# Moving five steps in the issue order of a hybrid DeltaNet and attention block

## What was changed

On ScalarE and VectorE the gate of z moves one tile earlier in the scan. The clearing of the first state moves behind the projection loop. The two high parts of q and k are made side by side (this alters only the first pair). In the attention the output gate of the second half moves ahead of the third row maximum, and on TensorE the fourth score product moves ahead of the transposes of the values.

```diff
@@ ScalarE, scan
                 for t in range(NT):
-                    if 0 < t <= PAIRS:
-                        z_exp(t - 1)
+                    if t < PAIRS:
+                        z_exp(t)
                     if t:
                         o_norms(t - 1)
                     if t % 2:
                         spill(halves_in(t)[0])
-                    if 0 < t <= PAIRS:
-                        z_sigmoid(t - 1)
+                    if t < PAIRS:
+                        z_sigmoid(t)
                     if t % 2 == 0:
                         spill(halves_in(t)[0])
@@ VectorE, before the projection loop
-                nc.vector.memset(state[:, 0], 0.0).then_inc(s_done, 1)
                 dve.wait_ge(kk_stored[0], 64)
...
                 s_dec = state[:, 2]
+                nc.vector.memset(state[:, 0], 0.0).then_inc(s_done, 1)
@@ VectorE, scan
                 for t in range(NT):
                     chunk(t, 0)
-                    if 0 < t <= PAIRS:
-                        z_plus(t - 1)
+                    if t < PAIRS:
+                        z_plus(t)
                     if t == 4:
                         split_lo(dve, N_G + 4, (N_G + 4) % 2)
                     if t:
                         o_scale(t - 1)
                     chunk(t, 1)
-                    if 0 < t <= PAIRS:
-                        z_gate(t - 1)
+                    if t < PAIRS:
+                        z_gate(t)
@@ ScalarE, attention
-                def high_part(p, n):
+                def high_parts(p):
                     for hh in range(2):
                         if p:
                             act.wait_ge(score_mm[hh], SLOTS * p)
-                    dst, src = ((q_hi, fq), (k_hi, fk))[n]
-                    act.wait_ge(f_normed, 2 * p + n + 1)
-                    nc.scalar.activation(dst, src, ACT.Copy).then_inc(qk_hi, 1)
+                    for n, (dst, src) in enumerate(((q_hi, fq), (k_hi, fk))):
+                        act.wait_ge(f_normed, 2 * p + n + 1)
+                        nc.scalar.activation(dst, src, ACT.Copy).then_inc(qk_hi, 1)
...
                 sigmoid(0, gate[:, :])
-                high_part(0, 0)
+                high_parts(0)
                 sigmoid(1, gate_b1)
                 split_up_hi(1)
-                high_part(0, 1)
                 store_m(0)
...
-                            high_part(p + 1, 0)
-                            high_part(p + 1, 1)
+                            high_parts(p + 1)
@@ VectorE, attention
                         low_part(p, 0)
                         low_part(p, 1)
+                        if p:
+                            out_gate(p - 1, 1)
                         row_max(p, 2)
                         row_max(p, 3)
...
                         row_max(p, 5 + 2 * v)
                         if v == 0 and p:
-                            out_gate(p - 1, 1)
                             add_squares(2 * p - 1)
@@ TensorE, attention
                     max_scores(p, 2)
+                    max_scores(p, 3)
                     turn_values(p, 0)
-                    fill(1)
-                    max_scores(p, 3)
-                    fill(5)
+                    fill(6)
                     turn_max(p, 0)
```

## The program it belongs to

```python
h = rmsnorm(x); proj = h @ w_in            # 1024 tokens, width 1024
y_a = gated_deltanet(qkv, z, b, a)         # 8 heads of 64, chunks of 64 in sequence
#   u = w - k_cum @ state; o = q_g @ state + a_qk @ u
#   state = state * g_last + k_tail^T @ u;  y = rmsnorm(o) * silu(z)
y_b = forgetting_attention(q, k, v, z, f)  # causal softmax with forget gate, 8 heads
#   y = rmsnorm(softmax(qk^T/8 + c_t - c_s) @ v) * silu(z)
gates = sigmoid(gate_logit + gate_b)
merged = g_a * (y_a @ w_up_gdn) + g_b * (y_b @ w_up_fox)
out = rmsnorm(x + merged @ w_out)
```

## Where the time went without the edit

| | |
|---|---|
| profiled execution's own time, span of its profile | 970.34 us, 968.5 us |
| busy: TensorE, VectorE, ScalarE | 931.1, 611.1, 447.2 us |
| mean granted TensorE clock | 0.995 |
| granted clock, 355.7 to 360 us | 0.62 |
| TensorE wait, scan, through-product (L1137) | 2.1 us in 2 |
| TensorE wait, row-maximum scores (L2185) | 6.1 us in 12 |
| TensorE wait, transpose of the maxima (L2202) | 5.2 us in 4 |
| TensorE wait, up-product (L2128) | 0.8 us and 0.4 us |

### Its profile

How to read it: one execution, slowest core, us unless ns; L and a number is a source line. 1 busy time by engine, 2 the same in 40 slices (tenths; PEclk the granted TensorE clock), 3 DMA queues, 4 the chain that set the end, 5 groups by cost and what they waited for, 6 DMA issues and landing times.

```text
span 968.5 us, 16052 instructions
## 1 busy us (share of the span) xinstructions
PE 931.1 (96%) x6484; PEld 704.3 (73%) x6484; DVE 611.1 (63%) x981; ACT 447.2 (46%) x778; POOL 19.7 (2%) x28
## 2 busy tenths in 40 slices
PE   4999999999999999999989999999999999999997
PEld 3778787788888867676765666666666888888886
DVE  7387568799999824464486676775773424236252
ACT  7465654532443315532646536456454533334131
POOL 1000002020000000000000000000000000000000
PEclk9999999999999999999999999999999999999999
DMA  8111351249323482322553325226123331223062
GB/s 250 38 47 45 94 174 47 67 167 203 92 85 109 149 234 66 100 69 88 136 180 88 109 99 153 78 85 166 33 66 109 130 109 55 87 109 109 23 202 80
DMA packets 115746, 104.89 MB, mean 108 GB/s; under 512 B 34193, under 2 KB 95761, under 8 KB 115289
## 3 DMA queue, kind: packets, MB, share of 16 engines
q1 hardware_dynamic: 104008, 80.27, 29.8%
q10 hardware_dynamic: 10512, 19.40, 5.5%
q0 software_dynamic: 1152, 4.19, 1.5%
HBM read 76.84 MB, written 27.00 MB: 107 GB/s over the span
## 4 chain that ended last, share of the span: by engine, by line
PE 43%; DVE 5%; issue 2%; ACT 1%; DVEq 0%; ACTq 0%
PE pj L2117 6%; PE pj L2119 5%; PE pj L2118 5%; PE pc L2248 3%; PE pa L2216 2%; PE pa L2185 1%; PE pj L2128 1%; DVE pa L1899 1%; PE pj L2130 1%; PE pj L2129 1%; DVE qk L1849 1%; PE pb L2274 1%; PE pb L2263 1%; PE pc L2383 1%; PE pc L2382 1%
## 5 line engine op out<-in xcount | busy, mean ns | idle before, releaser
L144 PE MATMUL pj<-h_hi,w_hi 128*128 128x512 f32 x504 | 204.1, 405 | 1.4 <-ACT xc L641 0.9
L145 PE MATMUL pj<-h_lo,w_hi 128*128 128x512 f32 x504 | 197.3, 391 | 0.0
L146 PE MATMUL pj<-h_hi,w_lo 128*128 128x512 f32 x504 | 197.0, 391 | 0.0
L144 PEld LDWEIGHTS pj<-h_hi,w_hi 128*128 128x128 f32 x504 | 94.7, 188 | 24.9 <-issue 2.4
L146 PEld LDWEIGHTS pj<-h_hi,w_lo 128*128 128x128 f32 x504 | 94.9, 188 | 20.5
L145 PEld LDWEIGHTS pj<-h_lo,w_hi 128*128 128x128 f32 x504 | 95.0, 188 | 18.1 <-issue 0.2
L2117 PE MATMUL pj<-h_hi,w_hi 128*128 128x512 f32 x248 | 102.0, 411 | 0.3 <-PEq L315 0.3
L2119 PE MATMUL pj<-h_hi,w_lo 128*128 128x512 f32 x248 | 96.9, 391 | 0.0
L2118 PE MATMUL pj<-h_lo,w_hi 128*128 128x512 f32 x248 | 96.7, 390 | 0.0
L641 ACT ACTIVATE xc<-pj 128x512 f32<-128x512 f32 x40 | 24.0, 600 | 106.9 <-PE pj L146 106.4
L2117 PEld LDWEIGHTS pj<-h_hi,w_hi 128*128 128x128 f32 x248 | 46.5, 188 | 19.2 <-issue 9.9
(11 more groups left out here) (355 smaller groups left out, 1838.8 us busy)
## 6 DMA issues: line engine op xcount, KB each, us to landing
w_raw<-in_w_in SPq DMA_DIRECT2D x48, 512.0 KB, 4.5
fox_scratch<-xc ACTq DMA_DIRECT2D x40, 256.0 KB, 3.0
qkv<-in_x SPq DMA_DIRECT2D x8, 512.0 KB, 6.8
fa<-rows_scratch POOLq DMA_DIRECT2D x8, 512.0 KB, 5.0
rv<-fr_scratch SPq DMA_DIRECT2D x16, 256.0 KB, 4.3
ma<-m_scratch SPq DMA_DIRECT2D x8, 512.0 KB, 4.1
rv<-in_w_out SPq DMA_DIRECT2D x8, 512.0 KB, 3.7
w_raw<-in_x SPq DMA_DIRECT2D x8, 512.0 KB, 5.0
```

Source lines behind the costliest of these rows:

```text
L144: nc.tensor.matmul(o, w_hi[:, slot, k], h_hi[:, k, cols], start=(k == 0), stop=False)
L145: nc.tensor.matmul(o, w_hi[:, slot, k], h_lo[:, k, cols], start=False, stop=False)
L146: last = nc.tensor.matmul(o, w_lo[:, slot, k], h_hi[:, k, cols], start=False, stop=(k == KT - 1))
```

## A guess before measuring

TensorE, busy for 96% of the span, was taken as the bound, any new wait adding to the end. Terms 4.0 (z gate), 1.7 (first pair) and 2.1 (later pairs) summed to 7.8, so 978 us, range 973.5 to 982.

## On the chip

The edit cost 1.3% of the run time.

The changed kernel takes 982.37 us (median of four, 981.04 to 984.55) against 970.35 for the kernel before: a ratio of 1.0129, interval 1.0106 to 1.0151, so about 12 us slower. The forecast was 978.0 with a range up to 982.0: the right side, too small.

A forecast was written before the change was run, and what follows sets the result against it.

The forecast's parts named there:

- the price of the z move, +4.0: Scan, second through-product: VectorE's chunk step waits for z loads, last estimated at 362; next through-product about 365.1, not 361.1: +4.0.
- the low-clock stretch: After the scan's first wait, clock granted 0.62 for 4.3 us; its disappearance was part of the strongest opposing case, 969.5 us.
- The clearing of the state: Scan: memset behind a weight split ending at 352.6 makes TensorE wait earlier; about +1 alone, swallowed by the z wait.
- The first pair's high parts: Attention, first pair: second sigmoid and weight split now follow the k half; bank-freeing product goes from 488.57 to about 490.3: +1.7.
- The output gate in pairs two to four: Attention: the gate, 0.69, goes ahead of row maxima that TensorE already waits 1.35 for: 3 x 0.69 = +2.1.
- The earlier score product: Attention, pairs two to four: only moves TensorE idle time within that stretch; no term in the sum.

## Looking back

### Why the prediction had the direction right and the size too small

**Main cause.** The exponential of the first z tile was put ahead of the second chunk step, but the last of the z loads lands only at 364.8 to 366.4 us in the traces that show ScalarE waiting for them, and VectorE takes its list in order. The state update behind the addition stood still, and so did TensorE. The z move alone took the kernel from 970.77 to 979.35 us, about 8.5 of the 12. With the same move and only the first z tile's two loads issued 6 us earlier, so that the exponential ran at 352.16 and waited for no load, the kernel took 970.44 against 970.72. So it was not the work that was too much for the first tile; its data was not there.

The Trainium skill, PSUM — Partial Sum Buffer, section Engine vs sequencer instructions, says that VectorE's queue is strict FIFO; the trace of the z move alone agrees, with 9.46 us idle ahead of the addition while the next update's state was done at 357.93.

**The step that failed: the price of the z move, +4.0, worked out with the last z load landing at 362.** That the second chunk step would wait for z was right; the term was too small. In the changed kernel the scan, where this term stands, cost 7.7 us, and the z move alone 8.5. Two things were missing from it, the landing and the clock.

The forecast had the issue times and the row of landings, 5.6 to 10.9 us, before it, and took a time from the middle. A semaphore that counts all eight loads is done with the slowest. Where the trace shows ScalarE waiting for them, the last issue plus the longest landing is when the exponential starts: 355.4 plus 9.4 is 364.8 in the changed kernel, 355.2 plus 11.1 is 366.3 with z moved alone. For the kernel before it would have been 353.9 plus 10.9, so 364.8, and the forecast's own sum then gives +6.8, which is what TensorE's wait grew by when z moved alone (8.9 for 2.1). In the changed kernel's profile the loads landed earlier than that, 1.5 us behind the forecast when both profiles are counted from the same start, and the second through-product came 5.5 us late where 4.0 was forecast.

**What was left out: the clock behind the new waits.** The forecast named the low-clock stretch only as something that might vanish. In the changed kernel the granted clock was 0.50 from 354 to 360 us and again from 368 to 372 (before: one stretch of 0.62 over 4.3 us), and 0.50 to 0.52 from 501 to 507 in the first attention pair. Behind the second through-product the scan lost another 2.2 us, and the first pair cost 2.9 where 1.7 was forecast. When idle time at these places was filled with products that nothing reads, the clock stayed at 1.00 wherever the filling lasted, the first pair cost 1.4 us, and the kernel took 979.35 for the changed kernel's 982.37. The scan's price did not fall in that profile (8.9 us), where z landed 2.3 us later, so what the clock costs in the scan is read from the granted clock and not shown by that run.

The Trainium skill, TensorE: Matmul & The Clock Gate, section Loop structure matters more than you think, says that a long wait for a DMA between matmuls lets TensorE's clock fall, so that the matmul behind it runs cold. The trace of the z move alone agrees: behind TensorE's wait of 7.1 us, at the end of the chain from the z loads, the granted clock was 0.50.

**The clearing of the state: not refuted.** It was priced at +1 alone and nothing beside the z wait. Alone the kernel took 970.75 us for 970.77, a ratio of 1.0004 (0.9990 to 1.0018), which tells it neither from zero nor from +1. It moves a wait (3.1 us ahead of the first product with the state in place of 1.78 ahead of the first through-product).

**The first pair's high parts: the wait held, the price is not settled.** Forecast +1.7, from a bank freed 1.7 us later. The wait grew from 0.4 to 1.9 us, alone and in the changed kernel. Alone the timing gives 1.0006 (0.9995 to 1.0016), under about 1.6 us; in the changed kernel this stretch cost 2.9 us, the lower clock included.

**The output gate in pairs two to four: the wait held, the 2.1 came out in part by luck.** Forecast 3 x 0.69 = 2.1. The earlier score product only split each wait, 0.8 ahead of the scores and 1.2 ahead of the transpose for 1.35 before, so TensorE's waits there grew by about 0.7 a pair. With every move but z kept, the stretch from the first to the last transposed maxima grew by 2.1 us (216.7 for 214.6), but with the high parts alone it grew by 0.5 too, from a longer wait for VectorE at the end of the first pair. In the changed kernel the stretch grew by only 0.7: that wait at the end of the first pair, 0.8 before, is gone there. It is gone with the filling too, where the clock of the first pair was full, so the slow products alone don't explain it.

**What stays open.** Everything but z costs 4.3 us by the medians, and the high parts and the clearing alone account for about 0.7 to 1 of it. The profile gives the later pairs some 2; what is left is near the spread of the runs. By the terms, the changed kernel's profile has 7.7, 2.9 and 0.7 where 4.0, 1.7 and 2.1 were forecast, and 1.3 us more that arose ahead of every move, at the start of the program. These are single profiled executions. The output gate and the score product were not timed by themselves.

### What to carry to other kernels

Before moving a step earlier in an in-order engine's list, look up when its data lands: for a semaphore that counts several loads, the last issue plus the longest landing, not the median. If the data is late, move the loads first; here the step then cost nothing that could be measured. Price a new TensorE wait as its length, and add a term for the products behind it, which may run at the lower clock.

### What the runs showed of the hardware that was not expected

The same wait did not always cost the clock: behind 3.1 us ahead of the first product with the state the granted clock was 0.50 in the changed kernel and 1.00 when the clearing was moved alone. The time of single executions of one kernel went with the mean clock: of 19 of the kernel before, the fastest took 966.62 us at a mean granted clock of 0.999 and the slowest 972.47 at 0.993, as much as several of the moves studied here cost.

Loads issued close together took very different times to land while the DMA engines were full: in the run that moved z alone, eight z loads of 256 KB, issued within 4.5 us, took from 5.8 to 11.1 us each, at a DMA share of about 1.0 and some 250 GB/s.
